# FFN up projection of a decoder step: eight products of quarters made seven, and the down projection put behind

## The chip, the cores and the metric

The kernel runs on one core of a Trainium2 chip. A time is the device time of that core in microseconds (us), the median of several executions. One execution was also taken by the hardware profiler; its rows are what the prediction is worked out from. The engines are called PE (TensorE, matmuls), PEld (its weight loads, which overlap the matmuls), ACT (ScalarE), DVE (VectorE), POOL (GpSimd) and SP (SyncE, which here only issues transfers). SBUF is the on-chip memory of 128 partitions, PSUM the eight banks that matmuls write.

## The reference

One decoder layer (token mixers, then a gated ConvFFN) runs over 512 prompt tokens and 8 x 4 sample tokens, so 544 token columns, with D_MODEL 2048 and D_FF 5632. The change touches the FFN alone. What it computes, with the residual h of the mixers:

```
xn = rmsnorm(h) * gain                              # (544, 2048)
u  = xn @ ffn_up                                    # (544, 2 * 5632): a gate half and a value half
c  = causal depthwise conv, 3 taps, over tokens, of u    # with the last two rows of each sequence carried in
y  = h + (silu(c_gate) * c_value) @ ffn_down        # (544, 2048)
ffn_conv_* = last two rows of u of each sequence
```

All values are float32.

## The kernel before

Activations lie feature-major: a tile is 128 features x 544 tokens, and the layer is 16 such tiles (KC). A matmul takes a 128 x 128 block of weights and one half of a tile's tokens (256, or 288 columns). To keep float32 accuracy with TensorE's faster float32r format every operand is split in two: ACT copies it rounded to float32r (`hi`), DVE subtracts that from the original (`lo`), and each block is multiplied in three passes, hi x hi, hi x lo (of the activations), lo (of the weights) x hi.

A unit of the up projection is 128 output features: 16 blocks x 3 passes x 2 halves of the tokens = 96 matmuls. Its weights arrive in two halves of 512 KB (SP issues them into four slots `raw`), and `split` makes hi (ACT, L1171) and lo (DVE, L1592) of each 128 x 1024 half into two buffers `whi`, `wlo`; a half has 48 matmuls. Units come in pairs, gate and value of the same features; there are 44 pairs, 88 units.

After a unit, DVE multiplies the PSUM result by the row of reciprocal norms `rs_f` into the row buffer `fx` (L2060 to L2062): the norm is applied to the output, so the matmuls need not wait for it. POOL puts the carried rows of the sequences into `fx` (L2221) and copies the last rows out (L2226, L2227). DVE does the three taps (L2068, L2071), ACT the silu (L1560), DVE the product of both halves (L2077, L2078), and ACT and DVE split it into `act_hi`, `act_lo`. The FFN is cut in four parts: 11 pairs of the up projection, then the share of the down projection that these 11 tiles of activations give (16 units of 11 blocks, 66 matmuls each), summed into `hbuf` by DVE (L2090).

Ahead of the FFN stands the output projection of the mixers, 16 units of 96 matmuls; DVE adds up h (L2026, L2029, L2032), ACT squares it, POOL adds the squares (L2208).

Each engine runs its own list in order, and waits on semaphores; nothing but these lists and waits sets the order.

Of the kernel before, what the change touches and what calls it, by code (L numbers as in the profile page):

```python
# [34 lines left out]
P = 128  # L35
# [28 lines left out]
U_UP = U_OUT + KC  # L64
U_PART = 2 * FQ + KC
# [3 lines left out]
H_UP = H_OUT + 2 * KC  # L69
# [69 lines left out]
def build(nc, A, O):  # L139
    ctx = ExitStack()  # L140
    with ctx:
# [33 lines left out]
        q_dram = nc.dram_tensor("q_spill", (P, QH, NT), F32, kind="Internal").ap()  # L175
        ya_dram = nc.dram_tensor("y_a_spill", (P, 4, NT), F32, kind="Internal").ap()
# [66 lines left out]
        yb_sum, rs_b = at(KVQ, 512), at(KVQ + 29 * NT, NT)  # L243
# [68 lines left out]
        def heads(w, n=P, parts=P):  # L312
# [32 lines left out]
        xin = [at(Z + i * NT, NT) for i in range(2)]  # L345
        ahi, alo = (t[:].rearrange("p (k t) -> p k t", k=FQ) for t in (ahi_t, alo_t))
        ahi_f = ahi.bitcast(F32)
        aw_ = aw_t[:]
        FX = AH + (2 * FQ + 1) * NT
        fx = [at(FX + ROW3 * i, ROW3) for i in range(2)]  # L350
        FACC = FX + 2 * ROW3
        facc = [at(FACC + (ROW3 - 2) * i, ROW3 - 2) for i in range(2)]
        o = FACC + 2 * (ROW3 - 2)
        fw = at(o, 6 * FC).rearrange("p (u k) -> p u k", u=2 * FC)
        assert o + 6 * FC <= RING
        h_sq = [at(Z + (2 + i) * NT, NT) for i in range(2)]
        h_sum_sq, rs_f = at(KVQ + 28 * NT, NT), at(CST + 2 * FC * 34, NT)
        hist = at(CST, 2 * FC * 16).rearrange("p (u b k) -> p u b k", u=2 * FC, b=NB)
        tail = at(CST + 2 * FC * 16, 2 * FC * 18).rearrange("p (u n) -> p u n", u=2 * FC)
# [7 lines left out]
        x_mm, x_rs = sem("x_squares_summed"), sem("x_rstd")  # L367
# [6 lines left out]
        n_mm, n_rs = sem("y_b_squares_summed"), sem("y_b_rstd")  # L374
# [3 lines left out]
        ya_made, ya_sqd, ya_add, ya_mm, ya_rs, ya_mul = (sem(n) for n in (  # L378
            "y_a_made", "y_a_squared", "y_a_squares_added", "y_a_squares_summed", "y_a_rstd", "y_a_normed"))
# [20 lines left out]
        c_hi, c_lo, c_pad = sem("cmp_rows_high_part"), sem("cmp_rows_low_part"), sem("cmp_pads_zeroed")  # L400
# [8 lines left out]
        late_in, b_new, q_pad = sem("late_constants_loaded"), sem("new_key_bias_made"), sem("sample_queries_padded")  # L409
# [36 lines left out]
        def rows3(x):  # L446

            return x[:, 2:2 + TP], x[:, 2 + TP:ROW3].rearrange("p (b n) -> p b n", n=SEG3)[:, :, 2:SEG3]

# [7 lines left out]
        def _(e):  # L457
# [121 lines left out]
            out_halves(0, True)  # L579
            with e.Fori(1, KC // 2) as i:  # L580
                out_halves(i, False)
            for part in range(PARTS):
                h0 = H_UP + 2 * U_PART * part
                with e.Fori(0, FQ) as i:
                    half_units(A["w_up"], i, h0, False, 2 * FQ * part)
# [1759 lines left out]
```

## Time and profile before

| | us |
|---|---|
| median of 3 runs (2982.23 to 2988.75) | 2983.62 |
| the profiled execution | 2992.32 |
| its span, first to last instruction | 2990.5 |

The span is what the rows cover; 1.8 us lie around it. The profiled execution is 8.7 us (0.3%) above the median of the runs without a profile.

### The profile page before, as it was taken

To read this page: it belongs to the slowest core of one execution; us is meant where nothing else is said; L and a number is where in the kernel's file an instruction comes from. 1 tells how busy PE (TensorE), PEld (TensorE's weight loads), DVE (VectorE), ACT (ScalarE), POOL (GpSimd) and SP (SyncE) were. 2 spreads that over 40 slices of the span, in tenths; PEclk is the share of its full clock that TensorE was granted. 3 is DMA by queue.
4 is the path that set the end of the run, shared out by engine and by line. 5 is a ranking of instruction groups with operands and counts; after the bars stand their busy time and mean duration, and the time that the engine had idled before them with its cause. 6 is when DMAs were issued, how large, how long until landed. Compare 5 with 4: busy or idle time off the path is not lost.

```text
span 2990.5 us, 53395 instructions
## 1 busy us (share of the span) xinstructions
PE 2868.4 (96%) x21857; PEld 2803.6 (94%) x21857; DVE 1285.8 (43%) x2043; ACT 763.4 (26%) x1139; POOL 223.7 (7%) x409
## 2 busy tenths in 40 slices
PE   4999999997998898998999999999999999999999
PEld 4999999987887678998999999999999999999999
DVE  4345422225453562445455334554235553355532
ACT  3113222332144352223222212222122221122211
POOL 3000000000122010111000000000000000000000
PEclk8999999997798896999999999999999999999999
DMA  5523222223034003332222232222332223322224
GB/s 153 162 86 101 80 80 85 80 92 112 1 115 143 8 1 114 108 109 93 92 84 86 78 96 92 84 91 72 89 100 86 89 71 92 97 90 85 80 83 133
DMA packets 101850, 268.73 MB, mean 90 GB/s; under 512 B 12418, under 2 KB 35586, under 8 KB 99754
## 3 DMA queue, kind: packets, MB, share of 16 engines
q1 hardware_dynamic: 96338, 248.20, 25.6%
q10 hardware_dynamic: 5256, 17.81, 2.3%
q8 instruction: 84, 1.38, 0.2%
q0 software_dynamic: 144, 1.11, 0.1%
q14 instruction: 28, 0.23, 0.0%
HBM read 249.95 MB, written 21.33 MB: 91 GB/s over the span
## 4 chain that ended last, share of the span: by engine, by line
PE 72%; DVE 2%; ACT 1%; issue 1%; POOL 0%; DMA 0%; ACTq 0%; DVEq 0%; POOLq 0%
PE ps L601 71%; PE ps L605 1%; DVE x_lo L2042 0%; POOL cmp_lo L2167 0%; DVE arena L1932 0%; DVE arena L1930 0%; ACT cmp_hi L1294 0%; ACT arena L1438 0%; ACT w_hi L1171 0%; DMA arena<-in_ffn_w 0%; DVE arena L1782 0%; DVE w_lo L1592 0%; DVE arena L1788 0%; ACT L1302 0%; DVE x_lo L2006 0%
## 5 line engine op out<-in xcount | busy, mean ns | idle before, releaser
L1592 DVE TENSOR_TENSOR w_lo<-w_whole,w_hi 128x1024 fp32r<-128x1024 f32 (+1 forms) x450 | 513.4, 1142 | 1329.4 <-ACT w_hi L1171 1320.9
L601 PE MATMUL ps<-x_hi,w_hi 128*128 128x256 f32 (+1 forms) x4896 | 1022.9, 291 | 48.3 <-DVE w_lo L1592 35.8
L601 PE MATMUL ps<-x_hi,w_lo 128*128 128x256 f32 (+1 forms) x4896 | 1018.9, 289 | 0.0
L601 PE MATMUL ps<-x_lo,w_hi 128*128 128x256 f32 (+1 forms) x4896 | 1016.2, 289 | 0.0
L1171 ACT ACTIVATE w_hi<-w_whole 128x1024 fp32r<-128x1024 f32 (+1 forms) x450 | 441.9, 983 | 1626.5 <-PE ps L601 1587.3
L601 PEld LDWEIGHTS ps<-x_hi,w_hi 128*128 128x128 f32 x4896 | 797.4, 190 | 54.3 <-issue 38.6
L601 PEld LDWEIGHTS ps<-x_lo,w_hi 128*128 128x128 f32 x4896 | 794.9, 190 | 0.0
L601 PEld LDWEIGHTS ps<-x_hi,w_lo 128*128 128x128 f32 x4896 | 789.8, 189 | 0.0
L601 PE MATMUL ps<-arena 128*128 128x128 f32 (+14 forms) x2268 | 385.4, 326 | 43.5 <-DVE arena L1782 7.8
L601 PEld LDWEIGHTS ps<-arena 128*128 128x128 f32 (+5 forms) x2268 | 326.0, 218 | 82.0 <-issue 17.2
L601 PE MATMUL ps<-act_lo,w_hi 128*128 128x256 f32 (+1 forms) x1408 | 290.2, 287 | 0.0
L601 PE MATMUL ps<-act_hi,w_lo 128*128 128x256 f32 (+1 forms) x1408 | 290.0, 287 | 0.0
L601 PE MATMUL ps<-act_hi,w_hi 128*128 128x256 f32 (+1 forms) x1408 | 289.4, 287 | 0.0
L601 PEld LDWEIGHTS ps<-act_hi,w_hi 128*128 128x128 f32 x1408 | 225.2, 188 | 0.7 <-issue 0.2
L601 PEld LDWEIGHTS ps<-act_lo,w_hi 128*128 128x128 f32 x1408 | 225.5, 189 | 0.0
L601 PEld LDWEIGHTS ps<-act_hi,w_lo 128*128 128x128 f32 x1408 | 225.2, 188 | 0.0
L2071 DVE SCALAR_TENSOR_TENSOR arena<-arena 128x560 f32<-128x560 f32 x176 | 141.1, 802 | 22.6 <-DVE arena L2068 5.5
L2226 POOL COPY arena<-arena 128x2 f32 (+1 forms) x88 | 19.5, 221 | 1284.1 <-DVE arena L2062 1284.1
L1562 ACT ACTIVATE act_hi<-act_whole 128x544 f32 (+1 forms) x44 | 29.0, 659 | 213.5 <-DVE act_whole L2078 213.5
L605 PE MATMUL ps<-arena 128*128 128x128 f32 (+6 forms) x293 | 49.5, 311 | 22.8 <-DVE arena L1920 12.0
L605 PEld LDWEIGHTS ps<-arena 128*128 128x128 f32 (+6 forms) x293 | 35.2, 143 | 38.4 <-DVE arena L1920 12.4
L1847 DVE TENSOR_TENSOR arena<-arena,ps 128x1024 f32<-128x1024 f32 (+1 forms) x28 | 32.0, 1142 | 60.9 <-PE ps L601 60.8
(221 smaller groups left out, 1398.0 us busy)
## 6 DMA issues: line engine op xcount, KB each, us to landing
w_whole<-in_w_up SPq DMA_DIRECT2D x176, 512.0 KB, 3.7
w_whole<-in_w_proj SPq DMA_DIRECT2D x96, 512.0 KB, 3.7
w_whole<-in_w_dn SPq DMA_DIRECT2D x64, 384.0 KB, 3.1
w_whole<-in_w_dn SPq DMA_DIRECT2D x64, 320.0 KB, 2.9
w_whole<-in_w_o SPq DMA_DIRECT2D x32, 512.0 KB, 3.8
w_whole<-in_w1c SPq DMA_DIRECT2D x16, 512.0 KB, 3.5
arena<-in_cache_kt SPq DMA_DIRECT2D x48, 128.0 KB, 2.4
arena<-in_x_t SPq DMA_DIRECT2D x4, 1088.0 KB, 10.7
```

Of the source, the lines that this page charges most:

```text
L601: return e.matmul(out, lhsT, rhs, start=start, stop=stop, skip_group_check=True)
L605: return e.transpose(out, in_, ident[0:n, 0:n])
L1171: e.activation(whi[h % 2][:, 0:n], raw[h % SLOTS][:, 0:n], ACT.Copy).then_inc(w_hi, 1)
L1562: e.activation(ahi[:, i], aw_, ACT.Copy).then_inc(act_hi, 1)
L1592: e.tensor_tensor(wlo[h % 2][:, 0:n], raw[h % SLOTS][:, 0:n], whi_f[h % 2][:, 0:n], ALU.subtract).then_inc(w_lo, 1)
L1847: e.tensor_tensor(x, x, y, ALU.add).then_inc(l_x, 1)
L2071: e.scalar_tensor_tensor(out=facc[q], in0=x[:, k:ROW3 - 2 + k], scalar=fw[:, u, k:k + 1], in1=facc[q], op0=ALU.mult, op1=ALU.add).then_inc ...
L2226: e.tensor_copy(tail[:, u, 0:2], fx[q][:, TP:TP + 2])
```

## The change

The up projection of a pair is a 2 x 2 matter of quarters: the input features in two halves of 8 tiles, the outputs gate and value, and the tokens in two halves of 272. Before, a pair needs eight products of quarters (a product being 8 blocks x 272 tokens). The change takes the seven-product form of such a 2 x 2 product (Winograd's variant of Strassen's): sums and differences of the weight quarters W11, W12, W21, W22 and of the activation quarters are made first, seven products are taken, and their results are added up.

- **Weights.** SP loads the four quarters of a pair (512 KB each). POOL makes four sums of 128 x 1024 (`weight_sum`: S1 = W21+W22, S2 = S1-W11, W11-W21, W12-S2). ACT and DVE split the seven operands (`high_w`, `low_w`) into two buffers `uhi`, `ulo`.
- **Products.** `product` runs 24 matmuls of 272 columns into one bank: for each of 8 blocks hi x hi, hi x lo, lo x hi together. Products r = 4, 5, 6 accumulate on the banks of earlier ones. Product j (numbered over all pairs, j = 7n + r) waits for `m_hi` and `m_lo`. `high_w(j)` waits until the last but one matmul of product j-2 is done (`m_half`), `low_w(j)` until its last (`m_mm`).
- **Sums after.** ACT copies p1 and c11 out of PSUM, DVE adds u2, u3, c22, c21, c12. The taps, the silu and the gate product stay, in another order.
- **Activations.** Since their combinations are now the operands, the norm and the gain are applied to h before the first product (`normed`, in place, after h is stored to DRAM), and combinations t1 to t4 and their hi and lo are made (seven operands of 8 tiles of 272 columns): hi by ACT, lo by POOL for five of them and by DVE for two.
- **Down projection.** The activations of all 44 pairs are stored to DRAM (`act_spill`), and the down projection runs behind the whole up projection, in the same four parts of 11 tiles; each part's activations are loaded back and split then. h is loaded back to be added.

The diff, cut to its core:

```diff
+            def product(n, r, bank0, m, first=False, begin=False):
+                e.wait_ge(m_hi, m + 1)
...
+                b = bank(bank0 + (0, 1, 2, 3, 0, 2, 3)[r], QT)
+                s = (0, 1, 0, 1, 0, 1, 0)[r] ^ (bank0 // 4)
+                e.wait_ge(m_lo, m + 1)
+                for k in range(HALF_K):
+                    if first:
+                        e.wait_ge(*lo_after(r, k))
+                    wh, wl = uhi[s][:, P * k:P * k + P], ulo[s][:, P * k:P * k + P]
+                    mm(b, wh, xch[r][:, k], k == 0 and r < 4, False)
+                    last = mm(b, wh, xcl[r][k], False, False)
+                    if k == HALF_K - 1:
+                        last.then_inc(m_half, 1)
+                    last = mm(b, wl, xch[r][:, k], False, k == HALF_K - 1)
+                last.then_inc(m_mm, 1)
```

ACT (for pair n; and the list ahead of pair 0 and behind the last):

```diff
+            def high_w(j):
+                n, r = divmod(j, 7)
+                if j >= 2:
+                    e.wait_ge(m_half, j - 1)
+                    e.wait_ge(m_lo, j - 1)
+                if r in (0, 4):
+                    e.wait_ge((in11, in12)[r // 4], 16 * (n + 1))
+                elif r == 5:
+                    e.wait_ge(in22[n % 2], 16 * (n // 2 + 1))
+                else:
+                    e.wait_ge(w_sum, 4 * n + {1: 2, 2: 3, 3: 1, 6: 4}[r])
...
+                e.activation(uhi[j % 2], src, ACT.Copy).then_inc(m_hi, 1)
...
+            for q, (r, k) in enumerate(HI_ORDER):
+                high_x(r, k)
+                if q == 19:
+                    p1_copy(0)
+                    high_w(2)
+                elif q == 39:
+                    high_w(3)
+                elif q == 47:
+                    high_w(4)
+            high_w(5)
+            c11_copy(0)
+            high_w(6)
+            high_w(7)
+            for n in range(1, PAIRS):
+                high_w(7 * n + 1)
+                high_w(7 * n + 2)
+                p1_copy(n)
+                high_w(7 * n + 3)
+                high_w(7 * n + 4)
+                high_w(7 * n + 5)
+                silu(n - 1)
+                high_w(7 * n + 6)
+                c11_copy(n)
+                if n + 1 < PAIRS:
+                    high_w(7 * n + 7)
+                store_act(n - 1)
...
+            for t in range(2):
+                high_act(0, t)
+            silu(PAIRS - 1)
+            split_down(0, 0)
+            for t in range(2, 6):
+                high_act(0, t)
+            store_act(PAIRS - 1)
+            split_down(0, 1)
+            for t in range(6, FQ):
+                high_act(0, t)
```

DVE:

```diff
+            def low_w(j):
+                n, r = divmod(j, 7)
+                e.wait_ge(m_hi, j + 1)
+                if j >= 2:
+                    e.wait_ge(m_mm, j - 1)
...
+                e.tensor_tensor(ulo[j % 2], src, uhi_f[j % 2], ALU.subtract).then_inc(m_lo, 1)
...
+            e.wait_ge(row_rs, 4)
+            e.wait_ge(h_out, 16 * KC)
+            for k in range(HALF_K):
+                normed(k, 0)
+            for k in range(HALF_K):
+                normed(k, 1)
+                normed(k, 3)
+                combined(xcw[3][:, k], quarter(hbuf, k, 1), quarter(hbuf, k, 0), (("b11", k), ("b12", k)))
+                combined(xcw[2][:, k], quarter(hbuf, k, 3), quarter(hbuf, k, 1), (("b22", k),))
+                combined(quarter(hbuf, k, 1), quarter(hbuf, k, 3), xcw[3][:, k], (("t1", k), ("t3", k)))
+            low_w(2)
+            for k in range(HALF_K):
+                normed(k, 2)
+            add_u2(0)
+            low_w(3)
+            for k in range(HALF_K):
+                low_x(4, k)
+            add_u3(0)
+            low_w(4)
+            for k in range(HALF_K):
+                combined(xcw[5][:, k], quarter(hbuf, k, 2), quarter(hbuf, k, 1), (("b21", k), ("t2", k)))
+            for k in range(HALF_K):
+                low_x(5, k)
+            low_w(5)
+            c22(0)
+            low_w(6)
...
+            for n in range(1, PAIRS):
+                low_w(7 * n + 1)
+                c12(n - 1)
+                tap(n - 1, 1, 1)
+                low_w(7 * n + 2)
+                tap(n - 1, 1, 2)
+                tap(n - 1, 0, 0)
+                low_w(7 * n + 3)
+                add_u2(n)
+                tap(n - 1, 0, 1)
+                low_w(7 * n + 4)
+                add_u3(n)
+                tap(n - 1, 0, 2)
+                low_w(7 * n + 5)
+                c22(n)
+                low_w(7 * n + 6)
+                gated(n - 1)
+                if n + 1 < PAIRS:
+                    low_w(7 * n + 7)
+                c21(n)
+                tap(n, 1, 0)
...
+            n = PAIRS - 1
+            for t in range(2):
+                low_act(0, t)
+            c12(n)
+            for q, k in ((1, 1), (1, 2), (0, 0), (0, 1), (0, 2)):
+                tap(n, q, k)
+            split_down(0, 0)
+            for t in range(2, 6):
+                low_act(0, t)
+            gated(n)
+            split_down(0, 1)
+            for t in range(6, FQ):
+                low_act(0, t)
```

POOL (`tails_of(n)` is four small copies; `history` one):

```diff
+            def weight_sum(n, s):
+                m = 4 * n
+                if s == 1:
+                    e.wait_ge(in21, 16 * (n + 1))
+                    e.wait_ge(in22[n % 2], 16 * (n // 2 + 1))
+                    if n >= 1:
+                        e.wait_ge(m_lo, 7 * (n - 1) + 4)
...
+                else:
+                    e.wait_ge(in12, 16 * (n + 1))
+                    e.wait_ge(w_sum, m + 2)
+                    e.wait_ge(m_lo, 7 * n + 2)
...
+                e.tensor_tensor(out, a, b, op).then_inc(w_sum, 1)
...
+            for n in range(PAIRS):
+                if n > 0:
+                    tails_of(n - 1)
+                weight_sum(n, 4)
+                history(n, 1)
+                if n + 1 < PAIRS:
+                    weight_sum(n + 1, 1)
+                history(n, 0)
+                if n + 1 < PAIRS:
+                    weight_sum(n + 1, 2)
+                    weight_sum(n + 1, 3)
+            tails_of(PAIRS - 1)
```

SP:

```diff
+            def pair_weights(n, between=None):
...
+                    e.wait_ge(m_lo, 7 * (n - 1) + 3)
+                quarter_in(W21, n, 2, in21)
...
+            def ffn_small():
+                e.wait_ge(f_xn, xn_after("t4", 7))
+                e.wait_ge(f_lod, len(LO_DVE))
+                e.wait_ge(f_lop, len(LO_POOL))
+                for dst, name in ((hist, "hist_f"), (fw, "ffn_w")):
+                    e.dma_start(dst, A[name]).then_inc(f_in, 16)
...
+            e.wait_ge(m_mm, end + 2)
+            act_part(0)
+            e.wait_ge(m_lo, end + 5)
+            e.wait_ge(w_sum, 4 * PAIRS)
+            down_halves(0, 0, True)
```

## Rows read from the trace of the kernel before

**Rows 1.** The page: engines' busy time, and the chain that ended last.

```profile
PE 2868.4 (96%) x21857; PEld 2803.6 (94%) x21857; DVE 1285.8 (43%) x2043; ACT 763.4 (26%) x1139; POOL 223.7 (7%) x409
...
PE ps L601 71%; PE ps L605 1%; DVE x_lo L2042 0%; POOL cmp_lo L2167 0%; DVE arena L1932 0%; DVE arena L1930 0%; ACT cmp_hi L1294 0%; ACT arena L1438 0%; ACT w_hi L1171 0%; DMA arena<-in_ffn_w 0%; DVE arena L1782 0%; DVE w_lo L1592 0%; DVE arena L1788 0%; ACT L1302 0%; DVE x_lo L2006 0%
```

**Rows 2.** Stretch, its us, busy us (instructions) by engine PE PEld DVE ACT POOL, PEclk.

```profile
1386.00:1393.00 7.00, 0.61 (x5) 0.39 (x4) 5.10 (x7) 4.08 (x6) 1.33 (x1) 0.70 0.23 82
1393.00:1402.00 9.00, 8.63 (x48) 8.66 (x49) 9.00 (x13) 8.98 (x15) 1.96 (x1) 0.66 0.01 2
1440.00:2820.00 1380.00, 1380.00 (x11013) 1379.67 (x11012) 615.22 (x965) 295.53 (x342) 83.46 (x244) 1.00 0.27 87
```

**Rows 3.** Timeline at the last output unit, and PE's last row: start us, us.

```profile
1386.20 0.41 PE L601 MATMUL ps<-x_hi,w_lo 128*128 128x256 f32 x2
...
1386.71 1.06 ACT L1171 ACTIVATE w_hi<-w_whole 128x1024 fp32r<-128x1024 f32 x1 [4.96 <-PE ps L601]
...
1387.80 1.22 DVE L1592 TENSOR_TENSOR w_lo<-w_whole,w_hi 128x1024 fp32r<-128x1024 f32 x1 [4.79 <-ACT w_hi L1171]
...
2986.60 0.41 PE L601 MATMUL ps<-act_hi,w_lo 128*128 128x256 f32 x2
```

**Rows 4.** Groups by shape, POOL, the whole span.

```profile
L2188 POOL TENSOR_TENSOR arena<-arena 128x256 f32<-128x256 f32 x8 | 6.0, 746 | 150.7 <-ACT arena L1457 150.7
...
L2227 POOL COPY arena<-arena 128x16 f32<-128x16 f32 x2 | 0.8, 422 | 0.0
```

**Rows 5.** Timeline, POOL and DVE side by side, 1389 and 1365 us.

```profile
1389.67 1.33 POOL L2208 TENSOR_TENSOR arena<-arena 128x544 f32<-128x544 f32 x1 [11.48 <-ACT arena L1538]
...
1389.76 1.82 DVE L2029 TENSOR_TENSOR arena<-arena 128x544 f32 x1
...
1364.37 1.85 POOL L2208 TENSOR_TENSOR arena<-arena 128x544 f32<-128x544 f32 x1 [10.29 <-ACT arena L1530]
...
1364.92 0.78 DVE L2026 TENSOR_TENSOR arena<-ps,arena 128x256 f32 x2
```

**Rows 6.** Timeline, POOL and DVE with both lists full, 9 to 22 us.

```profile
14.98 6.50 POOL L2123 TENSOR_TENSOR arena<-arena 128x544 f32<-128x544 f32 x3 [0.56 <-ACT arena L1187]
...
15.63 4.64 DVE L1592 TENSOR_TENSOR w_lo<-w_whole,w_hi 128x1024 fp32r<-128x1024 f32 x2
```

**Rows 7.** Groups by shape, DVE, 1425 to 1720 us: xcount, busy us, mean ns.

```profile
L1592 DVE TENSOR_TENSOR w_lo<-w_whole,w_hi 128x1024 fp32r<-128x1024 f32 x39 | 47.8, 1226 | 99.2 <-ACT w_hi L1171 98.3
L2071 DVE SCALAR_TENSOR_TENSOR arena<-arena 128x560 f32<-128x560 f32 x42 | 33.7, 802 | 5.6 <-DVE arena L2068 1.4 <-DVE arena L2071 1.4
L2068 DVE TENSOR_SCALAR arena<-arena 128x560 f32<-128x560 f32 x21 | 10.7, 512 | 3.1 <-DVE arena L2062 3.0
L2060 DVE TENSOR_TENSOR arena<-ps,arena 128x256 f32<-128x256 f32 x21 | 8.8, 419 | 0.0
L2077 DVE TENSOR_TENSOR act_whole<-arena 128x512 f32<-128x512 f32 x11 | 7.6, 692 | 0.5
```

**Rows 8.** Groups by shape, ACT, 1180 to 1720 us.

```profile
L1171 ACT ACTIVATE w_hi<-w_whole 128x1024 fp32r<-128x1024 f32 x76 | 80.5, 1059 | 294.2 <-PE ps L601 292.8 <-issue 1.4
L1560 ACT ACTIVATE arena<-arena 128x560 f32<-128x560 f32 x11 | 7.2, 655 | 0.0
L1171 ACT ACTIVATE w_hi<-w_whole 128x768 fp32r<-128x768 f32 x8 | 6.8, 844 | 27.3 <-PE ps L601 27.3
```

**Rows 9.** Timeline of ACT after the squares' sum, and transfers' times.

```profile
1403.15 0.47 ACT L1160 ACTIVATE arena<-ps,arena 128x256 f32<-128x256 f32 x1 [0.43 <-PE ps L601]
...
1404.04 0.66 ACT L1162 ACTIVATE arena<-arena 128x544 f32<-128x544 f32 x1
...
w_whole<-in_w_up SPq DMA_DIRECT2D x176, 512.0 KB, 3.7
...
out_kv_t<-arena ACTq DMA_DIRECT2D x1, 3264.0 KB, 10.7
```

**Rows 10.** Busy time in a stretch with a short idle time of PE.

```profile
1407.00:1410.60 3.60, 2.12 (x17) 1.90 (x16) 1.17 (x2) 1.06 (x1) 1.20 (x3) 1.00 0.40 155
```

More of the change, by code:

```diff
@@ L352, in build @@
+        xcw = [at(a + CW_, CW_).rearrange("p (k n) -> p k n", n=QT) for a in XC]
+        raw_u = [at(FRING + i * hw, hw) for i in range(8)]
+        W21, W11, S1_, W12, W22, S2_ = raw_u[0], raw_u[1], raw_u[2], raw_u[3], raw_u[4:6], raw_u[6:8]
+        uhi, ulo = ([t[:, s * hw:(s + 1) * hw] for s in range(2)] for t in (uhi_t, ulo_t))
+        uhi_f = [x.bitcast(F32) for x in uhi]
+        o = KVQ
+        fx = [at(o + ROW3 * i, ROW3) for i in range(2)]
+        FACC = o + 2 * ROW3
         facc = [at(FACC + (ROW3 - 2) * i, ROW3 - 2) for i in range(2)]
@@ L353, in build @@
         o = FACC + 2 * (ROW3 - 2)
[L354 to L359, printed above, removed]
+        awh = [at(o + NT * i, NT) for i in range(2)]
@@ L579, in _ @@
             out_halves(0, True)
[L580 to L589 removed]
+            with e.Fori(1, KC // 2 - 2) as i:
+                out_halves(i, False)
@@ new lines, in _ @@
+            act_part(1)
+            for q in range(2):
+                e.wait_ge(act_out[q], 16 * PAIRS // 2)
+            e.wait_ge(up_tail, 2 * FC)
+            e.dma_start(hd[:, 8:16], h_dram[:, 8:16]).then_inc(h_in[1], 16)
+            e.dma_start(O["tail_f"], tail).then_inc(stored, 16)
+            with e.Fori(1, KC // 2) as i:
+                down_halves(0, i, False)
+            for part in range(1, PARTS):
+                down_halves(part, 0, False)
+                if part + 1 < PARTS:
+                    e.wait_ge(units, U_DN + KC * part)
+                    act_part(part + 1)
+                with e.Fori(1, KC // 2) as i:
+                    down_halves(part, i, False)
@@ new lines, in _, with unit_down @@
+            for n in range(2):
+                for r in range(7):
+                    product(n, r, 4 * n, 7 * n + r, first=n == 0, begin=True)
+            with e.Fori(1, PAIRS // 2) as i:
+                for d in range(2):
+                    for r in range(7):
+                        product(2 * i + d, r, 4 * d, 14 * i + (7 * d + r))
+            def unit_down(i, part, d, first=False):
+                h = H_DN + 2 * KC * part + 2 * d
+                for half in range(2):
+                    e.wait_ge(w_lo, SLOTS * i + (h + half + 1))
+                    for k in range(DH[half]):
+                        c = DH[0] * half + k
+                        if first:
+                            e.wait_ge(act_lo, FQ * part + c + 1)
+                        wh, wl = (w[half][:, P * k:P * k + P] for w in (uhi, ulo))
+                        xh, xl = ahi[part % 2], alo[part % 2]
+                        for q, (w, x) in enumerate(((wh, xh), (wh, xl), (wl, xh))):
+                            start, stop = c == 0 and q == 0, c == FQ - 1 and q == 2
+                            lo, hi = halves(x[:, c])
+                            mm(bank(2 * d, 256), w, lo, start, stop)
+                            last = mm(bank(2 * d + 1, NT - 256), w, hi, start, stop)
+                    last.then_inc(units if half else used, 1)
@@ L1119, in _ @@
[L1119 to L1128 removed]
+                        e.wait_ge(y_add, KC * part - 1 + d)
@@ L1129, in _ @@
+                    unit_down(0, part, d, first=d == 0)
                 with e.Fori(1, KC // 2) as i:
@@ L1522, in _ @@
                 split(0, H_OUT + h)
-            with e.Fori(1, KC // 2) as i:
+            for i in range(1, KC // 2):
                 for c in range(2):
```

528 lines of the change are left out of this document (347 added, 181 removed).

## The prediction

> **What bounds the kernel now.** I read the page first: PE is busy 96% of the span, and 71% of the chain that ended last is one line of matmuls [rows 1]. Then the stretches: from 1440 to 2820 us PE has no idle time and the granted clock is 1.00, with 11013 matmuls in 1380 us, so 125.3 ns for one of 272 columns on average [rows 2]. ACT and DVE wait for PE, POOL does nearly nothing. The FFN is its number of matmuls times 125.3 ns. The only loss is at its start: 12672 matmuls (88 x 96 + 64 x 66) are 1588 us, and from the last output unit (1386.4) to the last matmul (2986.9) [rows 3] 1600.5 pass, so 12.6 us are lost there; PE is idle nearly 7 us and then runs some 9 us with a mean clock of 0.66 [rows 2].
>
> **What the change removes.** A pair goes from 192 matmuls (24.06 us) to 7 x 24 = 168 of 272 columns (21.05 us; the mean of today's 256 and 288): 44 x 3.01 = 132 us less. The 64 down units keep their matmuls. This is the whole gain, and it holds only if the other engines feed PE a product every 3.01 us.
>
> **The chain of one product.** Today hi starts 0.38 us after the last matmul of a half starts, takes 1.06, and lo starts 0.03 later and takes 1.22 [rows 3]. After the change `m_half` hangs on the last but one matmul, so counted from the end E of product j-2: hi from E+0.1 to 1.2, lo to 2.4, and I add 0.15 until PE issues: 2.6 us. Product j-1 covers 3.0, so undisturbed the chain costs nothing, with 0.4 to spare. That the passes of a chunk stand together thus uses up the cover and no more.
>
> **What disturbs it.** POOL gets four sums of 128 x 1024 in each pair. POOL's own price: 0.746 us for 256 columns [rows 4] and 1.33 for 544 unhindered [rows 5], so 2.0 to 2.1 ns a column, and 2.33 us for 1024. Such a sum and DVE's two-input instructions exclude each other: the 544 add on DVE that started 0.09 after POOL's took 1.82 and ended 0.58 after POOL's end, which is 544 columns at DVE's pace of about 1 ns; a DVE instruction with one input in PSUM kept its length (0.78 for two) under a POOL add [rows 5]. With both lists full they alternate: POOL's 544 (alone 1.33) and DVE's lo of 1024 (alone 1.23) take 2.3 a pair [rows 6]. So a lo that waits for a sum ends 1.1 us after it, a tap 0.6, and a sum that waits ends 2.2 after DVE's end.
>
> The Trainium skill (SBUF — State Buffer, "Who interferes with whom") states the same of a VectorE instruction with two SBUF inputs against a GpSimd one that reads SBUF, and that the holder keeps the port for its whole instruction. [Rows 6] agree on who waits, but 2.3 is less than 1.33 + 1.23 = 2.56; with whole lengths the four waits of a pair would each be 0.26 longer, 45 us more over the loop than below.
>
> A pair then runs like this; times in us from the moment at which product 0 is issued, in the order of the lists, each step at its row's length (lo 1.22, tap 0.80, first tap 0.51, gate product 0.69 and a small one, PSUM adds 0.42 [rows 7]; silu 0.65 [rows 8]; the larger tail copies 0.42 [rows 4], the smaller taken as half):
> - lo of 1 to 1.9, c12 to 2.4, tap to 3.1. POOL's four tail copies wait for c12 and last to 4.4. lo of 2 from 4.2 to 5.5. W12-S2 asked for at 4.6 runs behind it to 7.7; the next tap waits, to 8.3, the first tap to 8.75, and lo of 3 runs 8.7 to 10.0 where 7.2 to 8.4 was its turn. Product 3 starts at 10.15 instead of 9.03: 1.1 lost.
> - The sum S1 of the next pair waits for exactly this lo (`m_lo`), runs 10.1 to 12.4; the tap behind add u2 waits to 13.0, lo of 4 ends at 14.2, and product 4 starts at 14.35 instead of 13.15: 1.2 lost. W21's load was issued at 5.5 and lands 3.7 later [rows 9], in time.
> - The last tap ends at 15.3, lo of 5 at 16.4, in time. Only then may POOL copy the history and take S2, 16.9 to 19.2; lo of 6 ends at 20.3: 0.1 lost.
> - The third difference runs from 20.3 to 22.5, in front of the gate product (to 23.2); lo of 7 ends at 24.4 and the next product 0 starts at 24.5 instead of 23.45: 1.05 lost.
>
> Sum 3.45; a pair takes 24.5 against 24.06 today. Going through it again from this state gives the same 24.5. Check: in a pair DVE's own list is about 15.4 us long and the sums are 9.3, together 24.7, and only PSUM adds (2.2) and waits can lie under a sum. For 43 pairs: 148 us. Bounds: nothing, if the sums fall into DVE's waits; 5 us a pair (215), if whole lengths block and the copies too.
>
> The stalls are 1.2 us in 4 at most. A PE stretch with 1.5 idle in 3.6 keeps clock 1.00 [rows 10], so I leave the clock at full.
>
> **Start of the up projection.** Today the norm is applied after the matmuls; now it must be there before. From the last output unit: h summed 2.7, square 0.65, POOL's add 1.33, sum on PE about 1.1, reciprocal root 1.55 [rows 9], so `rs_f` at +8. Then DVE makes 48 and POOL 32 instructions of 272 columns, both with two SBUF inputs: alternating about 0.95 (0.28 + 0.57 + 0.1, scaled from the slopes above), and 16 DVE ones alone at 0.41: 37 us, +45. Product 1 needs the last of them, as they come block by block, so PE idles. Behind it DVE's list goes on in order: 4 lo (4.9), a wait for hi of 3 (1.2), 32 instructions of 272 columns (13.1), adds 0.9, POOL's eight lows and a sum in between (6): +71. Only now may `hist` and `ffn_w` be loaded (about 4), for which c11 and c22 wait in front of hi and lo of 6 (2.7), and product 6 itself: +79. Less the 21 of its matmuls 58 are lost, against 12.6 today: 45 more. Bounds: 22 (DVE's list without any blocking) and 65 (the products also at half clock). Spilling h costs nothing: ACT's queue idles nearly 5 us per half there [rows 3].
>
> **Into the down projection.** Part 0's activations (2992 KB, about 10 us by [rows 9]) are asked for after product 1 of the last pair and are there in time, as are the weights. But hi of the first down half stands on ACT behind the last silu, which needs c12 and five taps after the last product: +5.4, hi 0.84 [rows 8], lo 0.96: PE starts at about +7.4. The second half stands behind the last activation's store and its five chunks are split as they are used: unit 0 ends at about +17.5 instead of 8.3. I take 9.5; bounds 5 and 14. Later parts are split under way, as today.
>
> **The sum.** -132 + 148 + 45 + 9.5 = +70 us: the profiled execution goes to 3062 (span 3061). The median lies 0.3% under the profiled execution, so 2983.6 + 70 = 3053 (2.3% slower); its own range is 3015 to 3100. 0.2% is about what a measurement can tell here.
>
> **Rivals.**
> - *The sums cost PE nothing* (faster). DVE waits some 5.6 us of a pair, PSUM adds give 2.2 and the spare 0.4 of each product another 3; if the lists settle so that the four sums (9.3) lie there, a pair is 21.05: -132 + 45 + 9.5 = -78, 2906. For it: the room is there on paper. Against it: S1 waits for the very lo behind which taps stand. It decides from a stall under 1.8 us a pair, (132 - 54.5)/43.
> - *Half of it*: two sums hide, 1.8 us a pair: about 2983, either sign.
> - *The clock falls too.* If the stalls take the granted clock to its lower level for one product in seven, that product is 3 us longer, less the stall it covers (1.1): 43 x 1.9 = +82, 3135. For it: PE's clock did fall when it idled near 7 us [rows 2]. Against it: [rows 10].
>
> **Chances.** Three stalls a pair 0.56, sums hidden 0.20, half 0.14, clock 0.10. Slower takes 0.56, the clock's 0.10 and nothing of the half: 0.66. Same 0.06, out of the half. Faster 0.28: 0.20 and the other 0.08. The range of 2935 to 3105 leaves out most of the hidden case and the worse part of the clock's.
>
> **What would show it.** Right: w_lo on DVE far above 1.23 us on average, POOL near 2.3 or more per sum, PE idle before `uhi` matmuls released by DVE `ulo`, about 3.4 us a pair; 24.5 us from pair to pair; PE mostly idle for some 50 us after 1395. Wrong: `ulo` at 1.23, PE without idle time in the loop, 21.1 us a pair. A chain longer than 3.0 without any POOL instruction in it would say that the passes standing together are the cause, and not the port.

## The result

| | median, us | runs |
|---|---|---|
| before | 2986.18 | 2982.23 to 2992.63 (4) |
| after | 3059.74 | 3051.19 to 3061.03 (4) |

The ratio is 1.0226, 95% interval 1.0203 to 1.025: 2.3% slower, as forecast. The profiled execution of after took 3060.7 us (span 3058.9, forecast 3061), 0.03% above its median. The median was put 0.3% under the profile, as before; that is the 7 us between the forecast of 3053 and the result.

### The profile page after: what moved, and what is told of

It is laid out like the page before. It is cut to its first block, busy times and chain, and to the rows that moved or that the text cites. A ratio compares the mean times of both kernels' runs of the same rounds, so it can differ in the third digit from the quotient of the medians.

```text
span 3058.9 us, 50814 instructions
## 1 busy us (share of the span) xinstructions
PE 2796.7 (91%) x20801; PEld 2696.5 (88%) x20801; DVE 1743.5 (57%) x2284; ACT 942.6 (31%) x1399; POOL 776.8 (25%) x625
## 4 chain that ended last, share of the span: by engine, by line
PE 53%; DVE 11%; issue 8%; ACT 5%; DMA 0%; POOL 0%; ACTq 0%; SPq 0%; DVEq 0%; POOLq 0%
PE ps L754 51%; DVE u_lo L2304 7%; ACT u_hi L1735 3%; PE ps L758 1%; DVE arena L2320 1%; DVE arena L2314 0%; DMA arena<-in_w_dn 0%; POOL cmp_lo L2537 0%; DVE arena L2384 0%; DVE arena L2185 0%; DVE arena L2183 0%; DVE arena L2385 0%; DVE comb_lo L2324 0%; ACT cmp_hi L1483 0%; ACT arena L1627 0%
## 5 line engine op out<-in xcount | busy, mean ns | idle before, releaser
L754 PE MATMUL ps<-comb_hi,u_hi 128*128 128x272 f32 x2464 | 731.3, 297 | 135.3 <-DVE u_lo L2304 108.9
L754 PE MATMUL ps<-comb_hi,u_lo 128*128 128x272 f32 x2464 | 716.8, 291 | 0.0
L754 PE MATMUL ps<-comb_lo,u_hi 128*128 128x272 f32 x2464 | 714.4, 290 | 0.0
L2304 DVE TENSOR_TENSOR u_lo<-arena,u_hi 128x1024 fp32r<-128x1024 f32 x308 | 507.9, 1650 | 135.1 <-ACT u_hi L1735 135.1
L2595 POOL TENSOR_TENSOR arena<-arena 128x1024 f32<-128x1024 f32 x176 | 495.1, 2822 | 138.8 <-DMA arena<-in_w_up 138.8
L754 PE MATMUL ps<-x_hi,w_hi 128*128 128x256 f32 (+1 forms) x2080 | 438.3, 292 | 39.8 <-DVE w_lo L1845 33.6
L754 PEld LDWEIGHTS ps<-comb_lo,u_hi 128*128 128x128 f32 x2464 | 468.8, 190 | 0.0
L754 PEld LDWEIGHTS ps<-comb_hi,u_lo 128*128 128x128 f32 x2464 | 468.0, 190 | 0.0
L754 PE MATMUL ps<-x_hi,w_lo 128*128 128x256 f32 (+1 forms) x2080 | 431.8, 289 | 0.0
L754 PE MATMUL ps<-x_lo,w_hi 128*128 128x256 f32 (+1 forms) x2080 | 431.4, 289 | 0.0
```

The lines of the kernel that those rows point to most:

```text
L754: return e.matmul(out, lhsT, rhs, start=start, stop=stop, skip_group_check=True)
L2304: e.tensor_tensor(ulo[j % 2], src, uhi_f[j % 2], ALU.subtract).then_inc(m_lo, 1)
L2595: e.tensor_tensor(out, a, b, op).then_inc(w_sum, 1)
```

## The profile after

First the page of after, parts 1, 2 and 5; they answer to [rows 1].

```profile
PE 2796.7 (91%) x20801; PEld 2696.5 (88%) x20801; DVE 1743.5 (57%) x2284; ACT 942.6 (31%) x1399; POOL 776.8 (25%) x625
...
DVE  4345422235542643438888888888888883333332
...
PEclk8999999988897987996999999999999999999999
...
L2304 DVE TENSOR_TENSOR u_lo<-arena,u_hi 128x1024 fp32r<-128x1024 f32 x308 | 507.9, 1650 | 135.1 <-ACT u_hi L1735 135.1
L2595 POOL TENSOR_TENSOR arena<-arena 128x1024 f32<-128x1024 f32 x176 | 495.1, 2822 | 138.8 <-DMA arena<-in_w_up 138.8
```

PE has 1056 matmuls less and is busy 72 us less, in a longer span. DVE stands at 8 tenths through the loop. A `u_lo` takes 1.65 us on average where the same operation took 1.23 [rows 7], and a sum of POOL 2.82. The granted clock is at full through the loop.

The stretches of after answer to [rows 2]: from the last output unit to product 0, pair 0, the other 43 pairs, the first down unit, the other 63. The columns are the same.

```profile
1386.60:1397.70 11.10, 2.50 (x7) 1.27 (x5) 4.35 (x9) 4.71 (x8) 2.33 (x3) 0.72 0.06 25
1397.70:1469.40 71.70, 36.28 (x168) 31.78 (x169) 63.08 (x89) 25.88 (x61) 48.55 (x47) 0.67 0.12 42
1469.40:2513.90 1044.50, 948.31 (x7225) 917.63 (x7224) 908.81 (x947) 373.65 (x432) 584.26 (x428) 1.00 0.30 101
2513.90:2530.70 16.80, 10.09 (x66) 10.02 (x66) 13.12 (x21) 7.80 (x13) 1.96 (x4) 0.80 0.86 343
2530.70:3058.00 527.30, 523.47 (x4161) 523.03 (x4159) 176.98 (x286) 117.14 (x158) 0.00 (x0) 1.00 0.34 108
```

Four differences add up to the 68.4 us between the spans (3058.9 less 2990.5). **Loop:** 43 pairs in 1044.5 us, 24.29 each against 24.06: +9.9. **Start:** pair 0 ends 82.7 us after the last output unit, against 12.6 + 24.06 = 36.7 before: +46.0. **First down unit:** 16.8 less the 8.3 of its 66 matmuls: +8.5. **The other 63 units:** last matmul near 3055.1, so 524.4 us where 63 x 66 matmuls at 125.3 ns are 521.0: +3.4. What is left, 0.6, is the shift of the output projection's end and of what follows the last matmul.

Within the start, product 1 and product 6 of pair 0:

```profile
1406.90:1432.90 26.00, 7.64 (x24) 5.50 (x25) 25.27 (x36) 9.14 (x24) 20.13 (x22) 0.53 0.01 2
...
1463.80:1469.30 5.50, 5.47 (x24) 5.50 (x25) 3.33 (x3) 0.00 (x0) 5.50 (x2) 0.50 0.00 0
```

Where a pair loses its time, DVE's timeline in pair 20 (product 0 starts at 1931.55) shows, with POOL's behind it; the columns are start, length, and idle time before.

```profile
1932.28 1.22 DVE L2304 TENSOR_TENSOR u_lo<-arena,u_hi 128x1024 fp32r<-128x1024 f32 x1
...
1935.81 2.68 DVE L2304 TENSOR_TENSOR u_lo<-arena,u_hi 128x1024 fp32r<-128x1024 f32 x1 [1.19 <-ACT u_hi L1735]
...
1942.90 1.23 DVE L2304 TENSOR_TENSOR u_lo<-arena,u_hi 128x1024 fp32r<-128x1024 f32 x1 [1.07 <-ACT u_hi L1735]
...
1944.39 2.59 DVE L2376 SCALAR_TENSOR_TENSOR arena<-arena 128x560 f32<-128x560 f32 x1
1946.90 1.21 DVE L2304 TENSOR_TENSOR u_lo<-arena,u_hi 128x1024 fp32r<-128x1024 f32 x1
...
1948.95 2.66 DVE L2304 TENSOR_TENSOR u_lo<-arena,u_hi 128x1024 fp32r<-128x1024 f32 x1 [0.42 <-ACT u_hi L1735]
1951.54 2.87 DVE L2384 TENSOR_TENSOR arena<-arena 128x512 f32<-128x512 f32 x1
```

```profile
1935.02 2.39 POOL L2595 TENSOR_TENSOR arena<-arena 128x1024 f32<-128x1024 f32 x1
...
1943.02 3.36 POOL L2595 TENSOR_TENSOR arena<-arena 128x1024 f32<-128x1024 f32 x1 [3.34 <-DMA arena<-in_w_up]
...
1948.13 5.72 POOL L2595 TENSOR_TENSOR arena<-arena 128x1024 f32<-128x1024 f32 x2
```

Each sum meets an instruction of DVE with two inputs from SBUF, and one of the two is held. The sum at 1935.02 was first: the `u_lo` of product 2 was asked for at 1935.81 and ended at 1938.49, 1.08 behind the sum's end. The `u_lo` of product 4 (1942.90) was first, and the sum took 3.36 instead of 2.39; the tap behind it then took 2.59 instead of 0.80. The last two sums hold the `u_lo` of product 6 (2.66) and the gate product (2.87), and through the latter the next product 0.

The two rows of PE at product 2 show what comes of it: the product starts 0.15 after that `u_lo`, and its first matmul is followed 0.20 later, not 0.126.

```profile
1938.64 0.36 PE L754 MATMUL ps<-comb_hi,u_hi 128*128 128x272 f32 x1 [0.81 <-DVE u_lo L2304]
1938.84 0.28 PE L754 MATMUL ps<-comb_lo,u_hi 128*128 128x272 f32 x1
```

Counted from one product's last matmul plus 0.126 to the next one's first, a pair loses 0.86 on average ahead of product 0, 0.97 ahead of 2, and 0.37, 0.37 and 0.31 ahead of 4, 5 and 6: 2.9 in all. With 7 x 3.025 for the products and four slow first matmuls (0.3) that is the pair of 24.3.

## The experiments

**Theory:** POOL's sums of weights and DVE's instructions with two SBUF inputs exclude each other; with the passes together a product has only 0.4 us of cover, so a held `u_lo`, or one behind a held tap, stops PE. **Rival A:** the chain of a product is by itself longer than a product. **Rival B:** POOL's work comes too late for ACT, whatever it does to DVE. **Rival C:** DVE's list in its order is too long or placed wrongly, port or no port.

Times of kernels run together with the one before, whose median was 2986 to 2992. "Pair" is the mean time from product 0 to the next product 0 behind pair 0; "lost" are the waits ahead of a pair's products, as counted above, behind pair 1; both are from the profiled execution.

| | median, us (runs) | ratio to before, 95% | pair | lost |
|---|---|---|---|---|
| after | 3059.7 (4) | 1.0226, 1.0203 to 1.025 | 24.34 | 2.9 |
| e1 sums only write | 2920.2 (4) | 0.9756, 0.974 to 0.9772 | 21.19 | 0 |
| e2 passes apart | 3012.9 (7) | 1.0072, 1.005 to 1.0094 | 23.26 | 1.9 |
| e3 sums halved | 2997.9 (10) | 1.0012, 0.9999 to 1.0025 | 22.90 | 1.4 |
| e4 apart, only write | 2921.5 (1) | one run | 21.10 | 0 |
| e5 apart, halved | 3009.3 (12) | 1.0044, 1.002 to 1.0069 | 23.3 or 21.7 | see below |
| e6 e5, fourth sum on DVE | 3008.6 (6) | 1.0058, 1.0041 to 1.0075 | 23.19 | 1.9 |
| e7 e5, first taps on ACT | 2949.2 (4) | 0.9858, 0.9842 to 0.9874 | 21.74 | 0.5 |
| e8 start only writes | 3041.9 (1) | one run | 24.34 | 2.9 |
| e9 e7 with whole sums | 3000.0 (10) | 1.0028, 1.0017 to 1.0039 | 22.94 | 1.6 |
| e10 e7 with passes together | 2990.8 (10) | 0.9994, 0.9982 to 1.0007 | 22.70 | 1.2 |

**e1, the sums as writes only.** POOL is as long at each sum, but reads nothing.

```diff
-                e.tensor_tensor(out, a, b, op).then_inc(w_sum, 1)
+                for w in (HALF_K * P, HALF_K * P, HALF_K * P // 2):
+                    e.memset(out[:, 0:w], 0.0).then_inc(x_sum, 1)
+                    n_aux[0] += 1
+                    e.wait_ge(x_sum, KC + n_aux[0])
+                e.sem_inc(w_sum, 1)
```

> Each of POOL's four sums of a pair is replaced by memsets of the same target (1024 + 1024 + 512 columns, about as long as the sum), so POOL stays as busy and all waits stay, but its instruction reads nothing from SBUF. The products get wrong weights; the work of PE, ACT and DVE is the same. Theory (sums and DVE's two-input instructions exclude each other): lo (u_lo) falls from 1.65 to 1.22 us on average, PE's stalls in the loop go, a pair takes about 21.5 instead of 24.3 us, the time is about 2940. Rival A (the chain hi, lo of a product is too long now that the passes of a chunk stand together): lo still ends too late, a pair stays above 24, about 3055. Rival B (POOL is late with its sums as such): nothing changes, 3055.

It took 2920.2 (about 2940 was expected), 139.5 us less than after. Groups by shape of `u_lo` and POOL, and the stretch, from 1500 to 2350 us:

```profile
L2304 DVE TENSOR_TENSOR u_lo<-arena,u_hi 128x1024 fp32r<-128x1024 f32 x281 | 344.4, 1226 | 239.4 <-ACT u_hi L1735 239.4
...
L2376 DVE SCALAR_TENSOR_TENSOR arena<-arena 128x560 f32<-128x560 f32 x160 | 127.0, 794 | 0.0
```

```profile
L2598 POOL MEMSET arena<- 128x1024 f32 x320 | 305.5, 955 | 138.8 <-DMA arena<-in_w_up 123.2 <-POOLq L2601 6.1 <-issue 0.2
...
L2598 POOL MEMSET arena<- 128x512 f32 x161 | 84.8, 527 | 9.3
```

```profile
1500.00:2350.00 850.00, 850.00 (x6743) 850.00 (x6742) 606.80 (x883) 343.12 (x401) 444.66 (x721) 1.00 0.33 112
```

`u_lo` is back at 1.23 and the tap at 0.79, and PE never idles, though POOL's three writes last 2 x 0.96 + 0.53 = 2.44 of busy time for each sum, as a sum does (2.39). The Trainium skill (SBUF — State Buffer, "Who interferes with whom") says that a VectorE instruction with two SBUF inputs contends with a GpSimd one that reads SBUF and not with one that only writes; 1226 ns beside POOL's writes agree. Rivals A and B fall: the same chain, with POOL as long at work, costs nothing. In this trace `u_lo` ends 2.39 us behind the last matmul of product j-2, and where PE has waited it starts 0.15 behind it, so the chain is 2.54 (forecast 2.6) under a product of 3.03. All that a pair loses by the port, 24.34 - 21.19 = 3.15, makes 43 x 3.15 = 135 of the 139.5 us.

**e2, the passes apart.** The same 24 matmuls, but lo x hi of all chunks last, so that `m_half` comes eight matmuls (1 us) before a product's end.

```diff
                     last = mm(b, wh, xcl[r][k], False, False)
-                    if k == HALF_K - 1:
-                        last.then_inc(m_half, 1)
-                    last = mm(b, wl, xch[r][:, k], False, k == HALF_K - 1)
+                last.then_inc(m_half, 1)
+                for k in range(HALF_K):
+                    wl = ulo[s][:, P * k:P * k + P]
+                    last = mm(b, wl, xch[r][:, k], False, k == HALF_K - 1)
                 last.then_inc(m_mm, 1)
```

> In a product all blocks' hi x hi and hi x lo come first, then all lo x hi, so hi's buffer comes free 8 matmuls (1.0 us) earlier. Rival A (the chain): all stalls go, a pair 21.5 us, about 2940. Theory (exclusion by the sums): hi is earlier everywhere, but where a sum holds the port lo waits all the same; only lo of product 2, which is asked for 0.8 us after its sum began, can now come in front of that sum: 0.5 to 1.5 us a pair less, 2995 to 3040.

3012.9, 47 us less than after, as the theory had it. In the trace hi now starts 0.80 before the end of product j-2, and the chain has 1.36 to spare instead of 0.48. Two waits are left: 1.27 ahead of product 4, 0.62 ahead of product 0. Its groups by shape on DVE:

```profile
L2305 DVE TENSOR_TENSOR u_lo<-arena,u_hi 128x1024 fp32r<-128x1024 f32 x257 | 349.6, 1360 | 45.2 <-ACT u_hi L1736 45.2
L2377 DVE SCALAR_TENSOR_TENSOR arena<-arena 128x560 f32<-128x560 f32 x145 | 267.6, 1845 | 0.0
L2385 DVE TENSOR_TENSOR arena<-arena 128x512 f32<-128x512 f32 x37 | 106.7, 2883 | 0.0
```

The sums now hold taps (1.85 on average) rather than `u_lo`, and a `u_lo` behind a held tap is late all the same.

**e3, the sums halved,** passes together as in after: each sum in two instructions of 512 columns, between which DVE can go ahead.

```diff
-                e.tensor_tensor(out, a, b, op).then_inc(w_sum, 1)
+                w = HALF_K * P // 2
+                for q in range(2):
+                    last = e.tensor_tensor(out[:, w * q:w * q + w], a[:, w * q:w * q + w], b[:, w * q:w * q + w], op)
+                last.then_inc(w_sum, 1)
```

> Each sum is made by two POOL instructions of 512 columns (about 1.25 us each) instead of one of 1024. Theory: whoever waits for POOL waits for half as long at most, and DVE comes in between; PE's stalls fall from 2.9 us a pair to about 1.3, a pair 22.7, about 2990. Rival A: no change, 3060. Rival B: POOL has 0.18 us more per sum, so no change or slightly slower.

2997.9 (2990 was expected), 62 us less than after and level with before: cutting the length for which one sum holds DVE is worth more than the cover of e2. The pairs are not alike, 22.1 to 23.8. The halves of the sums, and the small part of the gate product:

```profile
L2597 POOL TENSOR_TENSOR arena<-arena 128x512 f32<-128x512 f32 x298 | 543.1, 1847 | 86.9 <-DMA arena<-in_w_up 86.9
...
L2385 DVE TENSOR_TENSOR arena<-arena 128x32 f32<-128x32 f32 x37 | 47.1, 1274 | 0.0
```

**e4, passes apart and sums as writes only.**

> Both edits: the passes apart, and the sums replaced by memsets (wrong weights as there). Theory: PE is the bound in either order once POOL reads nothing, so the same as the memsets alone within 0.3%, about 2940. Rival A: like the passes apart alone.

2921.5 against e1's 2920.2: where nothing is held, the order of the passes changes nothing. So the passes standing together cost time only by leaving a held `u_lo` less cover.

**e5, e2 and e3 together.**

> The passes apart and the sums in halves together; all results are computed. Theory: the two give different cover (hi earlier by 1 us; a shorter hold of the port), so their gains (46 and 65 us) add up for the most part: a pair near 22.0 us, 2945 to 2970, about 1% faster than the kernel before the change. Rival (both remove the same stalls, so that one covers the other): 2990 to 3000, like the halves alone.

The two gains don't add. Two of its 12 runs took 2965.5 and 2970.5 and ten 3004 to 3017. The profiled execution was the shortest, and holds both kinds of pair: 23.3 us until about pair 11, then 21.7 to the end. Its stretches:

```profile
1500.00:1716.70 216.70, 202.32 (x1574) 198.73 (x1573) 206.22 (x206) 81.93 (x94) 152.03 (x131) 1.00 0.31 104
1800.00:2341.70 541.70, 537.92 (x4202) 529.72 (x4201) 525.07 (x552) 219.56 (x251) 493.58 (x351) 1.00 0.33 110
```

The same list of instructions repeats itself in two ways: PE idles 7% in the one and under 1% in the other. If the ten other runs kept the first kind to the end, 32 more pairs at +1.6 make +51 us, about what they took longer (39 to 52). What throws it from the one into the other is open. Theory and forecast (2945 to 2970) hold for the second kind alone; the long runs lie beyond the rival's 2990 to 3000 too. The median of 3009 stands for the long runs.

**e6, e5 with the fourth sum (W12 - S2) on DVE.**

```diff
+            def fourth_sum(n):
+                e.wait_ge(in12, 16 * (n + 1))
+                e.wait_ge(w_sum, 3 * n + 2)
+                e.wait_ge(m_lo, 7 * n + 2)
+                e.tensor_tensor(S2_[n % 2], W12, S2_[n % 2], ALU.subtract).then_inc(x_sum, 1)
...
                 low_w(7 * n + 5)
+                fourth_sum(n)
                 c22(n)
```

> As the one with both, and W12-S2 moves from POOL to DVE, behind lo of product 5. Theory: the port is held 1.07 us for it instead of 2.14, and nobody waits for POOL in front of product 2 or 3: a pair 21.4 to 21.8, 2930 to 2950. Rival C (DVE's own list, now about 16.5 us of a pair, is what makes lo late): slower than with both edits alone by up to 20 us.

3008.6 where 2930 to 2950 was expected: one sum less on the port is worth nothing here. The waits of ACT from 1500 to 2350 us (in total, times, longest), then the `u_lo` of product 6 in pair 21:

```profile
ACT u_hi L1736 <- PE ps L754: 285.4, 181, 2.0
ACT u_hi L1736 <- DVE arena L2392: 146.3, 37, 4.1
...
ACT u_hi L1736 <- DVE arena L2332: 62.1, 37, 1.7
```

```profile
1942.08 2.28 DVE L2305 TENSOR_TENSOR u_lo<-arena,u_hi 128x1024 fp32r<-128x1024 f32 x1 [0.80 <-ACT u_hi L1736]
```

The hi of product 6 now waits for the sum in DVE's list (L2332), 1.7 in each pair, and PE loses 1.0 ahead of product 6 and 0.93 ahead of the next product 0. The first wait takes both rival C and the port. The late hi alone uses up the cover and no more: at 1.23 the `u_lo` of 1942.08 would have let product 6 start at 1943.46, and its turn was at 1943.47. But it meets a sum and takes 2.28, in every pair 1.06 longer than alone on average. The gate product behind it is held too (1.76 and 1.27 for its two parts, 0.69 and 0.18 alone), and the `u_lo` that waits for it is late for product 0. The long wait of ACT for the gate product (L2392) stands ahead of the hi of product 1, where PE loses nothing.

**e7, e5 with the two first taps of a pair on ACT.** Not only is DVE's list shorter; on DVE the first tap stood between a `u_lo` and the next and waited for POOL's copy of the history.

```diff
+            def first_tap(n, q):
+                e.wait_ge(up_hist, 2 * n + 2 - q)
+                e.wait_ge(m_sum, sum_after(("c12", "c21")[q], n))
...
+                u = 2 * n + q
+                e.activation(facc[q], fx[q][:, 0:ROW3 - 2], ACT.Copy, scale=fw[:, u, 0:1]).then_inc(up_conv, 1)
...
                 high_w(7 * n + 1)
+                first_tap(n - 1, 1)
                 high_w(7 * n + 2)
...
                 high_w(7 * n + 3)
+                first_tap(n - 1, 0)
                 high_w(7 * n + 4)
```

> As the one with both, and the first tap of each row is made by ACT (0.65 us each) instead of DVE (0.51 and a hold of the port of 0.3). Theory: 0.6 us of port less a pair, and no tap in front of lo of 3 that waits: 0 to 15 us less than with both alone. Rival C: 1 us of DVE's list less is worth more, 30 us.

2949.2, 1.4% faster than before and 110 us less than after. Against e5's median it is 60 us less, more than either reading had (0 to 15, and 30). Groups by shape of DVE, and the stretch:

```profile
L2320 DVE TENSOR_TENSOR u_lo<-arena,u_hi 128x1024 fp32r<-128x1024 f32 x275 | 432.8, 1574 | 66.2 <-ACT u_hi L1736 62.7
L2393 DVE SCALAR_TENSOR_TENSOR arena<-arena 128x560 f32<-128x560 f32 x157 | 184.2, 1174 | 0.0
```

```profile
1500.00:2350.00 850.00, 833.37 (x6588) 828.70 (x6587) 783.83 (x786) 401.41 (x472) 713.69 (x549) 1.00 0.33 110
```

`u_lo` is still held (1.57 on average, more than in e2), but it ends inside the cover; PE loses 0.5 a pair, all ahead of product 0. The pair of 21.74 is no shorter than e5's second kind (21.7), which has the taps on DVE. What e7 has over e5 is that its four runs (2944.8 to 2951.7) are all short, and that its profiled execution has no stretch at 23.3, which is about 16 of the 21 us between the two.

**e9 and e10, which part of e7 it is.** e9 is e7 with the sums whole, e10 is e7 with the passes together.

> The passes apart and the two first taps of a pair on ACT, POOL's four sums whole as in the changed kernel. The run with the sums halved as well took 2949, with the taps left on DVE 3009, with neither 3013. If what was worth the time is the room in DVE's list (the two taps and the places at which they waited), halving the sums adds little and this run is at 2945 to 2970. If the length for which one sum holds DVE up counts as well, the taps alone give about half, 2975 to 3000. If the gain of the earlier run came from the phase in which the lists settle, and not from the taps, it is at 3005 or above.

> The three passes of a chunk together as in the changed kernel, the sums halved and the two first taps on ACT: against the run at 2949 only the order of the passes differs. With the passes together a product's chain (hi, lo) has 0.4 us of cover left, with them apart about 1.4. If the cover is what the remaining blocked lo lack, this run is 15 to 40 us slower, 2965 to 2990; if taps and sums no longer meet the lo, it is the same, 2945 to 2955. The same edit to the kernel with halved sums and the taps on DVE took 2998 (together) against 3009 (apart), the other way round, so a third reading, that the order of the passes only moves the phase of the lists, would allow it to be faster than 2949.

3000.0 and 2990.8. The taps on ACT are worth 13 us with whole sums (e2 to e9) and 60 with halved ones (e5 to e7); halving is worth 4 us with the taps on DVE (e2 to e5, less than the scatter of their runs) and 51 without (e9 to e7); the passes apart cost 11 us in e5 against e3 and gain 42 in e7 against e10. So e9 fell at the slow edge of the middle reading, and e10 a microsecond beyond the first. No single edit makes e7's time: with long sums, or with the passes together, the taps on ACT do not give it. But what is counted from e5 is counted from its long runs, and in its second kind of pair e5 reaches e7's pair. So the runs do not show whether the taps on ACT take a wait away or only keep the lists out of the longer rhythm, as the third reading has it. In e10 the wait of 0.35 ahead of product 5 and those ahead of 2, 4 and 6 (0.1 each) come back with the cover gone.

**e8, the start.** The 40 activation lows that POOL makes ahead of the loop become writes; the rest is after.

```diff
-                x = X_WHOLE[r](k)
-                e.tensor_tensor(xcl[r][k], x, xch_f[r][:, k], ALU.subtract).then_inc(f_lop, 1)
+                for q in range(2):
+                    last = e.memset(xcl[r][k].bitcast(F32)[:, QT // 2 * q:QT // 2 * (q + 1)], 0.0)
+                last.then_inc(f_lop, 1)
```

> Only the start of the up projection is touched: POOL's 40 lows of the activations are replaced by memsets of the same targets (so the lows of five operands are zero and the last bits of the result are lost). Step of the prediction: DVE's 48 instructions and POOL's lows exclude each other there, about 37 us together against 20 for DVE alone: product 1 ends some 15 us earlier and the whole is 15 to 22 us shorter than the changed kernel, near 3042. Rival (the start is as long as DVE's and ACT's chain of dependent steps): no change.

3041.9, 18 us less than after; pair 0 takes 51.3 instead of 71.7 us, its product 1 15.2 instead of 26.0. DVE by shape from 1400 to 1470 us, first in after, with POOL's lows, then in e8:

```profile
L2320 DVE TENSOR_TENSOR arena<-arena 128x272 f32<-128x272 f32 x32 | 23.8, 778 | 0.8
L2314 DVE SCALAR_TENSOR_TENSOR arena<-arena 128x272 f32<-128x272 f32 x26 | 15.0, 627 | 0.0
L2324 DVE SCALAR_TENSOR_TENSOR comb_lo<-arena,comb_hi 128x272 fp32r<-128x272 f32 x16 | 10.4, 714 | 0.0
...
L2611 POOL TENSOR_TENSOR comb_lo<-arena,comb_hi 128x272 fp32r<-128x272 f32 x37 | 34.8, 969 | 11.8 <-ACT comb_hi L1739 11.8
```

```profile
L2320 DVE TENSOR_TENSOR arena<-arena 128x272 f32<-128x272 f32 x32 | 12.7, 435 | 0.8
L2314 DVE SCALAR_TENSOR_TENSOR arena<-arena 128x272 f32<-128x272 f32 x26 | 11.5, 495 | 0.0
L2324 DVE SCALAR_TENSOR_TENSOR comb_lo<-arena,comb_hi 128x272 fp32r<-128x272 f32 x16 | 5.8, 431 | 0.0
```

These three groups lose 49.2 - 30.0 = 19 us to the port. POOL's writes are also shorter than its lows (two of 0.21 against 0.97), so it is these rows of DVE, more than the time, that point at the port. It is the same mechanism as in the loop, and about a third of the 62 us that PE loses at the start; that the other two thirds are the length of DVE's own list and the loads behind it is the prediction's account, which no run took apart.

## Why the prediction was right, point by point

- **Fewer matmuls, -132.** Confirmed by e1, in which nothing else is left in the loop: 21.19 a pair where 21.05 was taken. A matmul takes 126.05 ns with the passes together, not 125.3, 6 us over the loop.
- **The chain, 2.6 under 3.0.** Measured 2.54 under 3.03. That the passes together "use up the cover and no more" is e4 against e1 (no difference) beside after against e2 (47 us).
- **Three stalls, 3.45 a pair, pair 24.5.** Mechanism right, size 0.3 too large: 2.9 and 0.3 of slow first matmuls, pair 24.3. The places were off. They were put ahead of products 3, 4 and 0 and are ahead of 2 and 0, with the rest spread over 4, 5 and 6. The step that failed is the tail copies "last to 4.4": they end 3.5 behind product 0 (0.69 and three of 0.19, less overlaps), as the 16-column copy that took 0.42 in before [rows 4] takes 0.19 in after; the rows of before below say why. So W12 - S2 got ahead of the `u_lo` of product 2 and not behind it. Then S1 waited for W21 to land (3.34 idle, at 1943.02), a load counted as in time: SP issued it at 1938.52, when the held `u_lo` of product 2 had ended, 7.0 behind product 0 and not 5.5, and it took 4.4 and not the 3.7 of [rows 9]. One stall so moved the next.

Three rows of before, a first tap of DVE and two 16-column copies of POOL:

```profile
1438.51 0.52 DVE L2068 TENSOR_SCALAR arena<-arena 128x560 f32<-128x560 f32 x1 [0.17 <-DVE arena L2062]
...
1438.67 0.41 POOL L2227 COPY arena<-arena 128x16 f32 x1
...
1426.84 0.19 POOL L2221 COPY arena<-arena 128x16 f32 x1
```

The copy at 1438.67 ends 0.05 behind the first tap that had begun before it, as all 74 copies of 0.41 to 0.52 on that line do from 1400 us on, and the one at 1426.84, which began as a first tap ended, takes 0.19. So the 0.42 of [rows 4] was the length of a held copy, not the copy's own price. In after only the first of the four tail copies meets a tap (0.69).

- **Start, +45.** 58 lost were forecast and 61.5 measured (82.7 less the 21.2 of pair 0's matmuls), so +49. The reciprocal norm was there at +9.05 (forecast +8), product 1 ended at +46.3 (+45), pair 0 at +82.7 (+79). The lows of POOL took 0.97 each against 0.95, and e8, which replaces them, is 18 us shorter.
- **Down projection, +9.5.** PE started at +6.9 (7.4) and the first unit ended at +16.9 (17.5): +8.5. The 3.4 us of the other units were not foreseen: 1.4 are one wait of PE at 2539 for the `u_lo` of the third unit, whose weights came late (ACT waited 6.8 for their load), and the later units take 8.30 where 8.27 was counted.
- **The clock.** It stayed at 1.00 with PE idle 9% of the loop in pieces of at most 1.6 us, as [rows 10] bore out; that rival falls. At the start it was 0.67 on average: product 6 of pair 0 ran at 0.50, the lower level, in 5.5 us, part of the bound of 65 that the start was given.
- **The sum** of +70 against 68.4 owes something to chance: the loop came out 9 us better than forecast (+9.9 against 43 x 0.44 = 18.9), the start 4 worse (46 against 42, counted alike), the down projection 2.5 worse.
- **The hidden case** (2906) is not what after does. e1, which leaves the sums out, shows about what it would take (2920), and e7 gets most of the way to it. Its condition, under 1.8 us of stalls a pair, is somewhat too wide: e2 with 1.9 is slower than before, e3 with 1.4 level, e7 with 0.5 faster. e9 with 1.6 and e10 with 1.2 lie at +0.3% and level, so the point is nearer 1.3; the start and the down projection took 49 + 12 = 61 and not 54.5, the matmuls 6 more, so (126 - 61)/43 = 1.5, and two or three slow first matmuls a pair (0.2) go off that.

Open stays what sets the two rhythms of e5, and whether e7's last 0.5 (each pair takes 21.2 or 22.4) can be had in the same way. A shorter start was tried only as in e8, which leaves POOL's lows out.

## What to carry to other kernels

Before work is moved to an idle engine, ask whether its operands come over what the busy engine beside it needs: here POOL's 9.5 us a pair cost DVE 6 (its list is busy for 15.1 us of a pair in e1, 21.2 in after) and PE 3. What counts is not how long the held instruction gets but whether it still ends inside the cover, so cover, the length of one blocking instruction and what is queued ahead of the critical one are to be tried together: each alone gave a part, or even the other sign. And where lists wait for each other, run a kernel several times: e5 took 2966 or 3009 with the same instructions.

## What the runs showed of the hardware

- A product that PE had to wait for takes 3.10 us and one it did not 3.025 (passes together): the first matmul is followed 0.20 later instead of 0.126. In e1 and e4 one product of 301 waits, and it alone shows it.
- The order of the passes changes a pair that never waits by 0.09 us: 21.19 together (e1), 21.10 apart (e4).
- Where lists exclude each other, a small instruction is held as long as a large one. In e3 the gate product's small part of 32 columns took 1.27 on average (0.18 alone). In after, POOL's history copies of 16 columns took 1.13 behind the start of a `u_lo` and 0.42 behind that of a first tap, half of them each; a copy of that size that meets nothing takes 0.20 in before.
- A first tap has one input from SBUF, and POOL's writes do hold it: in e1 those that began 0.13 behind the start of a write took 0.70, the others 0.51.

```profile
1947.04 1.13 POOL L2632 COPY arena<-arena 128x16 f32<-128x16 f32 x1 [0.66 <-DVE arena L2376]
...
L2373 DVE TENSOR_SCALAR arena<-arena 128x560 f32<-128x560 f32 x80 | 48.3, 604 | 3.8
```

- Of the two, the later one waits for the first, but not for its whole length: `u_lo` and a sum, 1.23 and 2.39 when they come first, took 3.47 and 3.48 together in the two meetings shown, 0.15 less than their sum. The Trainium skill (SBUF — State Buffer, "Summary: rules for kernel authors") has the second of two such instructions blocked until the first finishes; the trace nearly agrees, and the 0.15 is what lies outside.
